# A decoder layer with 32 experts on one core: order of TensorE's work, size of the weight pieces, row fetches, front and end changed together

## What was changed

- Among the experts, TensorE does gate and up of expert i+1 between turning the hidden rows of expert i and its down matmul, and the weights are requested in that order.
- A chunk of gate and up holds one row of 8 KB for each partition (all 2048 columns of one row block) in place of two rows of 4 KB. A chunk of the down matrix takes two neighbouring rows, also 8 KB. Gate and up of a big expert therefore end together, and VectorE starts on both after the eighth chunk.
- Rows are fetched into two buffers, up to three experts ahead by the issuing loop; results have two buffers and two semaphores.
- The turns of the gate scale, the residual and the gates, done after the last expert before, are done one by one between small and tiny experts ("chores"). Zeros are stored in place of the last expert's result rows; its result goes to the tokens by a one-hot matmul, and TensorE adds the rows in PSUM.
- In the front, SyncE's stream of weights doesn't wait for the constants, the first norm is done in two halves, and the prompt's side steps of the attention stand at other places of TensorE's and ScalarE's order.

```diff
+BUFS = 5
+
+
+STORES = (NE // 2, NE // 2 - 1)
+FIRST_LATE = NE - STORES[0]
+GU_CHUNKS, DN_CHUNKS = 8, 4
+
+
+def gu_used(it, j):
+
+    if not isinstance(it, int) or it == 0:
+        return it * EXP_CHUNKS + (j + 1)
+    return it * EXP_CHUNKS - DN_CHUNKS + j + 1
+
+
+def dn_used(it, j):
+
+    if not isinstance(it, int) or it == NE - 1:
+        return it * EXP_CHUNKS + (GU_CHUNKS + j + 1)
+    return (it + 1) * EXP_CHUNKS + DN_CHUNKS + j + 1
...
-        XR = acc[:, 0, :]
+        XR = [acc[:, i, :] for i in range(2)]
+        YB = [yb, acc[:, 2, :]]
         XT = c3(carve(DT * P), P)
         HT = c3(carve(DT * P), P)
         MOE_END = cursor[0]
-        last_rows = carve(TOPK * D, last_at)
+        base = h2n
+        hT_rows = hT.rearrange("p a b -> p (a b)")
+        y_last, token_hot = hT_rows[:, 0:D], c3(hT_rows[:, D:D + NT * P], P)
+        zeros = hT_rows[:, 1536:1792]
...
-        w_dn = t["w_down"][0].rearrange("e (k p) n -> e p k n", p=P)
-
-
-        GU = [divmod(j, 4) for j in range(8)]
+        w_dn = t["w_down"][0].rearrange("e (k p two) n -> e p k (two n)", p=P, two=2)
...
-            sp.wait_ge(in_const, 16)
-            sp.wait_ge(in_c, 16 * 5)
...
-            def load_expert_chunk(it, e, j):
-
-                if not isinstance(it, int) or it:
-                    sp.wait_ge(chunks_used, (it - 1) * EXP_CHUNKS + (j + 1))
-                else:
-                    sp.wait_ge(used, NSTREAM - SLOTS + j + 1 if j < SLOTS else NSTREAM)
-                one = bass.ds(e, 1)
-                if j < 8:
-                    gu, kq = GU[j]
-                    src = w_gu[one, :, 2 * kq:2 * kq + 2, FF * gu:FF * gu + FF].rearrange("a p k n -> (a p) k n")
-                    sp.dma_start(c3(wide[:, j, :], FF), src).then_inc(expert_in[j], 16)
-                else:
-                    src = w_dn[one, :, 2 * (j - 8):2 * (j - 8) + 2, :].rearrange("a p k n -> (a p) k n")
-                    sp.dma_start(c3(wide[:, j, :], D), src).then_inc(expert_in[j], 16)
+            def load_gate_up(it, e):
+                for j in range(GU_CHUNKS):
+                    if not isinstance(it, int) or it:
+                        sp.wait_ge(chunks_used, gu_used(it - 1, j))
+                    else:
+                        sp.wait_ge(used, min(NSTREAM - SLOTS + j + 1, NSTREAM))
+                    src = w_gu[bass.ds(e, 1), :, j, :].rearrange("a p n -> (a p) n")
+                    sp.dma_start(wide[:, j, :], src).then_inc(expert_in[j], 16)
+
+            def load_down(it, e):
+                for j in range(DN_CHUNKS):
+                    if not isinstance(it, int) or it:
+                        sp.wait_ge(chunks_used, dn_used(it - 1, j))
+                    else:
+                        sp.wait_ge(used, NSTREAM)
+                    src = w_dn[bass.ds(e, 1), :, j, :].rearrange("a p n -> (a p) n")
+                    sp.dma_start(wide[:, GU_CHUNKS + j, :], src).then_inc(expert_in[GU_CHUNKS + j], 16)
 
             def load_bias(it, e):
                 if not isinstance(it, int) or it:
                     sp.wait_ge(bb_ready, it)
                 sp.dma_start(bgrow[0:1, :], t["b_gu"][0, bass.ds(e, 1), :]).then_inc(brow_in, 16)
 
-            def expert_loads(it, e):
-                load_bias(it, e)
-                for j in range(EXP_CHUNKS):
-                    load_expert_chunk(it, e, j)
-
-            expert_loads(0, 0)
+            load_bias(0, 0)
+            load_gate_up(0, 0)
+            load_down(0, 0)
             sp.wait_ge(ids_ready, 1)
-            for it in range(1, NE):
-                e = sp.value_load(eid[0:1, RANKS[it]:RANKS[it] + 1], min_val=0, max_val=NE - 1)
-                expert_loads(it, e)
+            before = 0
+            for it in range(1, NE + 1):
+                if it < NE:
+                    e = sp.value_load(eid[0:1, RANKS[it]:RANKS[it] + 1], min_val=0, max_val=NE - 1)
+                    load_bias(it, e)
+                    load_gate_up(it, e)
+                if it > 1:
+                    load_down(it - 1, before)
+                before = e
...
             sp.wait_ge(back_in, 1)
-            for i in (2, 0, 1):
-                a, n = TILES[i]
-                dst = ring[0:n, 2 * i:2 * i + 2, :].rearrange("p s c -> p (s c)") if i < 2 else last_rows[0:n, :]
-                sp.dma_start(dst, Y4[TOPK * a:TOPK * (a + n), :].rearrange("(p k) n -> p (k n)", k=TOPK)
-                             ).then_inc(back[i], 16)
-            sp.wait_ge(y_ready, 1)
-            sp.dma_start(o["y_prompt"][0, 0:P, :], acc[:, 0, :]).then_inc(y_out, 16)
-            sp.wait_ge(y_small, 1)
-            sp.dma_start(o["y_sample"].rearrange("b t n -> (b t) n"), acc[0:NSM, 2, :]).then_inc(y_out, 16)
-            sp.wait_ge(y_ready, 2)
-            sp.dma_start(o["y_prompt"][0, P:NPR, :], acc[:, 1, :]).then_inc(y_out, 16)
+            for i, (a, n) in enumerate(TILES):
+                sp.wait_ge(chunks_used, gu_used(NE - 1, 2 * i + 1))
+                sp.dma_start(wide[0:n, 2 * i:2 * i + 2, :].rearrange("p s c -> p (s c)"),
+                             Y4[TOPK * a:TOPK * (a + n), :].rearrange("(p k) n -> p (k n)", k=TOPK)).then_inc(back[i], 16)
+            for i, (a, n) in enumerate(TILES):
+                sp.wait_ge(y_ready, i + 1)
+                dst = o["y_prompt"][0, a:a + n, :] if i < 2 else o["y_sample"].rearrange("b t n -> (b t) n")
+                sp.dma_start(dst, base[0:n, i, :]).then_inc(y_out, 16)
...
-                if not isinstance(it, int) or it:
+                if not isinstance(it, int):
                     pool.wait_ge(rows_turned, it)
+                elif it > 1:
+                    pool.wait_ge(rows_turned, it - 1)
                 pool.wait_ge(info_ready, it + 1)
                 pool.sem_inc(pool_step, 1)
                 pool.indirect_dma_start(
-                    XR[:, 0:D // n], None, H2.rearrange("t (h n) -> (t h) n", h=n),
+                    XR[it % 2 if isinstance(it, int) else 0][:, 0:D // n], None, H2.rearrange("t (h n) -> (t h) n", h=n),
                     bass.IndirectOffsetOnAxis(ap=rows_of[:, at, 1:2], axis=0),
-                    bounds_check=NTOK * n - 1, oob_is_err=False).then_inc(rows_in, 16)
+                    bounds_check=NTOK * n - 1, oob_is_err=False).then_inc(rows_in[it % 2 if isinstance(it, int) else 0], 16)
...
+            for it in range(-3, NE):
+                if it + 3 < NE:
+                    fetch_rows(it + 3, (it + 3) % BUFS, WAYS[it + 3])
+                if it == -2:
+                    biases(0, 0)
+                    n_big += 1
+                if 1 <= it + 2 < NE and WAYS[it + 2] == 1:
+                    biases(it + 2, n_big)
+                    n_big += 1
+                if it + 1 == NE - 1:
+                    pool.indirect_dma_start(
+                        Y4.rearrange("t (h n) -> (t h) n", h=4),
+                        bass.IndirectOffsetOnAxis(ap=rows_of[:, (NE - 1) % BUFS, 0:1], axis=0), zeros, None,
+                        bounds_check=NTOK * TOPK * 4 - 1, oob_is_err=False).then_inc(zeroed, 16)
+                if 0 <= it < NE - 1:
+                    store_rows(it, it % BUFS, WAYS[it])
...
-                for j in pair:
-                    copies_of(j)
                 if gi == 0:
                     softplus(Z, T1, dl_ready)
                 exponentials(gi + 1)
+                for j in pair:
+                    copies_of(j)
...
+                if isinstance(it, int) and it == NE - 1:
+                    act.wait_ge(last_zeroed, 1)
+                    for g in range(4):
+                        rows = slice(CAP // 4 * g, CAP // 4 * (g + 1))
+                        last = act.activation(y_last[rows, 256 * g:256 * g + 256], PS[rows, 4, 0:256], ACT.Copy,
+                                              scale=gate_of[rows, at:at + 1])
+                    last.then_inc(y_scaled, 1)
...
+                sigmoids(it, WAYS[it])
                 if it + 1 < NE:
                     copy_turned(it + 1, WAYS[it + 1])
-                copy_result(it, it % 3, WAYS[it])
+                if it:
+                    copy_result(it - 1, (it - 1) % BUFS, WAYS[it - 1])
+                    if it - 1 in CHORE_AFTER:
+                        act_chore(*CHORE_AFTER[it - 1])
+                copies_hidden(it, WAYS[it])
+            copy_result(NE - 1, (NE - 1) % BUFS, WAYS[NE - 1])
...
+                for half in ((slice(0, 4), slice(4, DT)) if k == 0 else (slice(0, DT),)):
+                    n = half.stop - half.start
+                    chain(TT(hT[:, half, :], xT[:, half, :], rst.unsqueeze(1).to_broadcast([P, n, NTOK]), ALU.mult))
+                    if half.start:
+                        low_part_of_rows(slice(0, 4))
+                    sh = modT[:, 3 * k * DT:(3 * k + 1) * DT, :]
+                    for m in range(half.start, half.stop):
+                        last = TS(hT[:, m, 0:NPR], hT[:, m, 0:NPR], gs[:, k, m, 0:1], sh[:, m, 0:1], ALU.mult, ALU.add)
```

(196 more changed lines are left out.)

268 lines of the change are left out of this document (149 added, 119 removed).

## The program it belongs to

```python
D_MODEL = 1024; SEQ = 256; DEC_BATCH = 8; DEC_SEQ = 4; N_EXPERTS = 32; TOP_K = 4; D_FF = D_MODEL
def decoder_layer(x, c, ...):
    sh1, sc1, ga1, sh2, sc2, ga2 = adaln(c, w_ada, b_ada)      # silu(c) @ w_ada + b_ada
    h = modulate(x, g_norm1, sh1, sc1)
    q_sb, k_sb, v_sb, q_mb, k_mb, v_mb, g_sb, g_mb = project_mixer_inputs(h, pos, w_in, q_norm_g, k_norm_g)
    o_sb, o_mb = attend(q_sb, k_sb, v_sb, q_mb, k_mb, v_mb)
    x = x + ga1 * merge_branches(o_sb, o_mb, g_sb, g_mb, w_br_sb, w_br_mb, w_out)
    h2 = modulate(x, g_norm2, sh2, sc2)
    return x + ga2 * moe_ffn(h2, w_router, b_router, w_gu, b_gu, w_down, b_down)
def moe_ffn(...):
    top_logit, top_e = lax.top_k(x @ w_router + b_router, TOP_K); gate = softmax(top_logit)
    # for each expert e, on the rows xb of the tokens that chose it:
    g, u = split(xb @ w_gu[e] + b_gu[e], 2)                    # w_gu[e]: 1024 x 2048
    g = minimum(g, 7); u = clip(u, -7, 7)
    y = ((u + 1) * g * sigmoid(1.702 * g)) @ w_down[e] + b_down[e]   # w_down[e]: 1024 x 1024
    # y times the token's gate is summed over its 4 experts
```

## The kernel as it stood

| | |
|---|---|
| time, median of 3 runs | 1684.99 us (1682.88 to 1687.78) |
| profiled execution | 1689.25 us, span 1687.6 us |
| TensorE busy | 1378.4 us (82%) |
| VectorE, ScalarE, GpSimd busy | 407.9, 287.8, 305.5 us |
| moved by DMA | 547.06 MB, mean 324 GB/s |
| `wide<-in_w_gu` and `wide<-in_w_down` | 256 + 128 issues of 1024 KB |
| mean granted TensorE clock | 0.908 of full speed |

### Profiler output for the unedited kernel

How to read it: one execution, slowest core, us unless ns; L and a number is a source line. 1 busy time by engine, 2 the same in 40 slices (tenths; PEclk the granted TensorE clock), 3 DMA queues, 4 the chain that set the end, 5 groups by cost and what they waited for, 6 DMA issues and landing times.

```text
span 1687.6 us, 21658 instructions
## 1 busy us (share of the span) xinstructions
PE 1378.4 (82%) x8263; PEld 724.2 (43%) x8263; DVE 407.9 (24%) x775; ACT 287.8 (17%) x498; POOL 305.5 (18%) x289
## 2 busy tenths in 40 slices
PE   5697976787899768998989899898988989877763
PEld 2356753343589634343433434343343434322221
DVE  2256244534112442111111102111111111100006
ACT  1222443334143110100000101100010010000001
POOL 1345522231157110100101010100101010000003
PEclk9898997898899779999999999999999999986665
DMA  9663776696554738999999999999999999999963
GB/s 338 247 250 137 272 257 228 222 337 212 200 176 149 277 110 279 409 410 409 409 409 409 397 409 399 410 405 384 409 398 409 360 409 409 388 409 407 406 273 140
DMA packets 159403, 547.06 MB, mean 324 GB/s; under 512 B 14575, under 2 KB 14695, under 8 KB 155906
## 3 DMA queue, kind: packets, MB, share of 16 engines
q1 hardware_dynamic: 141856, 496.93, 76.7%
q0 software_dynamic: 16544, 45.72, 7.5%
q10 hardware_dynamic: 898, 3.01, 0.5%
HBM read 540.35 MB, written 13.63 MB: 328 GB/s over the span
## 4 chain that ended last, share of the span: by engine, by line
PE 50%; DMA 18%; SPq 17%; DVE 7%; ACT 4%; issue 3%; POOL 1%; ACTq 0%; POOLq 0%; DVEq 0%
PE PS L1488 44%; DMA wide<-in_w_gu 11%; SPq L505 9%; SPq L508 7%; PE PS L1655 4%; DMA ring<-in_w_in 3%; DMA wide<-in_w_down 2%; SPq L513 1%; DMA arena<-token_rows,rows_of 1%; ACT arena L969 1%; DMA arena<-in_x_sample 1%; PE PS L1818 1%; PE PS L1631 0%; DVE arena L1154 0%; DMA ring<-in_cache_mb_v 0%
## 5 line engine op out<-in xcount | busy, mean ns | idle before, releaser
L1488 PE MATMUL PS<-wide,arena 128*32 128x256 f32 (+2 forms) x4416 | 794.0, 509 | 93.4 <-DMA wide<-in_w_gu 55.8
L1488 PEld LDWEIGHTS PS<-wide,arena 128*32 128x32 f32 (+2 forms) x4416 | 322.9, 140 | 535.1 <-issue 328.9
L648 POOL DMA_INDIRECT choice_rows<-arena,rows_of x32 | 32.7, 1022 | 722.9 <-ACT arena L983 418.6
L582 POOL TENSOR_TENSOR WL<-ring,WL 128x1024 fp32r<-128x1024 f32 x48 | 117.9, 2467 | 147.7 <-ACT WL L725 147.6
L1488 PE MATMUL PS<-WH,WL 128*128 128x288 f32 x768 | 109.6, 305 | 13.5 <-issue 8.6
L1488 PEld LDWEIGHTS PS<-WH,WL 128*128 128x128 f32 x768 | 108.0, 197 | 17.3 <-issue 11.3
L969 ACT ACTIVATE arena<-PS 128x128 f32<-128x128 f32 (+2 forms) x64 | 24.5, 397 | 383.4 <-PE PS L1818 383.4
L725 ACT ACTIVATE WL<-ring 128x1024 fp32r<-128x1024 f32 x56 | 58.2, 1056 | 165.7 <-DMA ring<-in_w_in 97.0
L1386 DVE COPY small<-PS 128x1 f32<-128x1 f32 x32 | 5.1, 158 | 331.3 <-PE PS L1488 331.3
L1488 PE MATMUL PS<-WL,WH 128*128 128x512 f32 (+1 forms) x288 | 70.0, 402 | 17.1 <-DVE WH L1087 10.5
L1655 PE MATMUL PS<-cst,ring 128*128 128x128 f32 x512 | 65.6, 285 | 16.7 <-ACT arena L817 9.2
(11 more groups left out here) (271 smaller groups left out, 1102.0 us busy)
## 6 DMA issues: line engine op xcount, KB each, us to landing
wide<-in_w_gu SPq DMA_DIRECT2D x256, 1024.0 KB, 18.0
wide<-in_w_down SPq DMA_DIRECT2D x128, 1024.0 KB
ring<-in_w_ada SPq DMA_DIRECT2D x24, 1024.0 KB, 7.1
ring<-in_w_in SPq DMA_DIRECT2D x20, 1024.0 KB, 8.1
ring<-in_cache_sb_k SPq DMA_DIRECT2D x32, 256.0 KB, 4.8
ring<-in_cache_sb_k POOLq DMA_DIRECT2D x32, 256.0 KB, 5.6
ring<-in_cache_sb_v SPq DMA_DIRECT2D x32, 256.0 KB, 3.7
ring<-in_cache_sb_v POOLq DMA_DIRECT2D x32, 256.0 KB, 4.7
```

The source lines that it names most:

```text
L582: pool.tensor_tensor(low, raw_half(h), high.bitcast(F32), ALU.subtract).then_inc(mix_low, 1)
L648: pool.indirect_dma_start(Y4.rearrange("t (h n) -> (t h) n", h=n), bass.IndirectOffsetOnAxis(ap=rows_of[:, at, 0:1], axis=0), yb[:, 0:D // ...
L1488: return T.matmul(out, lhsT, rhs, start=start, stop=stop, skip_group_check=True)
```

## On the chip

Change in run time: -3.8%.

The kernel takes 1620.36 us (1619.32 to 1621.53) against 1685.17 us before in the same comparison: the ratio is 0.9615, 95% interval 0.9598 to 0.9632.

The account below looks back on a forecast made before the run. The prediction took the weight loads among the experts to bound the kernel. From 1685 us it took 41 for the experts, 15 for the end and 5 for the front, giving 1624 us, range 1598 to 1652.

Parts of the forecast that it names:

- The bound among the experts: Among the experts, the weight loads set the time: DMA share 1.02 at 404 and 400 GB/s, TensorE not full.
- The rate of 8 KB pieces: Expert weight loads: 8 KB pieces should raise the ceiling from 409 to about 425 GB/s, with a mean of 420.
- The experts' term: From 680 to 1630 us, about 382 MB at 420 in place of 402 GB/s: 41 us less.
- What the order is for: Among the experts, next gate and up ahead of down hides turns and hidden-row waits, keeping TensorE's pace at 91% busy.
- strongest danger: TensorE becomes the bound: 10 us exposed per 9 big experts, less about 20 slack, gives 1694 us; slower had 0.04.
- The front: Ahead of the experts, earlier w_ada requests and a halved norm: 5 us less.
- The end: After the last weights land, 32 of 47 us left: turns and last store leave, reload, three additions, scaling stay; 15 less.

## Review

### Why the predicted time was right, and which of its terms weren't

The time was forecast at 1624 us and measured at 1620.4, against 1685.2 before. That the total came so close is luck: the experts gave 16 us less than forecast and the front 28 us more, and the two misses nearly cancel. The mechanism named for the experts, the bound by the loads and the larger piece, was right.

**Main cause.** Of the 70 us between the two profiled executions 58 lie in two places. Ahead of the experts TensorE stands idle 24.7 us less, and its same matmuls take 8.0 us less (473.1 us busy at a mean granted clock of 0.89, then 465.1 at 0.91), so the first expert starts 32.7 us earlier. Among the experts the weights come in pieces of 8 KB, at 421 GB/s under a full DMA share in place of 409, and the new order of TensorE lets it keep that pace: 25.4 us. The end gives 11.9. With the pieces alone put back to 4 KB the kernel took 1642.7 us (22 more), with the order of TensorE and of the loads alone put back 1654.6 (34 more), with the attention's side steps alone put back 1639.8 (19 more), and with one wait ahead of the fifth projection alone put back 1627.7 (7 more). The first two overlap, so these don't add up to 65. No run put back the end or the deeper row fetches alone, so what these are worth by themselves isn't shown.

**The bound among the experts: right.** It was read from a DMA share of 1.02 beside a TensorE busy 87% of the time. With everything changed but the size of the pieces, the experts took 1025.1 us against 1025.4 before: a better order alone gains nothing under a full DMA share. In the middle the mean rate did rise from 402 to 405 GB/s; the edges of the phase took that back.

**The rate of 8 KB pieces: right in kind, a little high.** The forecast took it from the loads of w_ada, the modulation's weights, in the same trace (422 and 428 GB/s in windows of 4 us) and put the ceiling at 425 and the mean at 420. Measured were 421 and 417. The Trainium skill, DMA: Bandwidth & Descriptors, section "Why small descriptors are slow (HBM only)", gives about 3 cycles of overhead for each packet beside one cycle for 32 B. By that an estimate for 4 against 8 KB is 131/128 against 259/256, a gain of 1.2%; the runs show 2.9% (409 to 421 under a full share), and the measurement decides.

**The experts' term: the right sign, too large, 41 forecast and 25 measured.** The sum was 382 MB at 420 GB/s in place of 402. The long middle came close: 417 in place of 420 costs about 7 us. The rest was lost at the edges, which the sum left out. The last expert's down chunks go into the buffers that the down matmul of the expert before it frees, and in the new order that matmul stands behind the last gate and up. So they were requested one by one as TensorE freed them, and the queue ran low: 60 us at 391 and 22 us at 224 GB/s. Against 417 that is (417-391)*60 + (417-224)*22 = 5.8 MB, by estimate 14 us; before, the same reckoning against 402 for the last 18.6 us at 204 GB/s gives 9 us. The start cost a little more too: until the share was full, 13.0 MB came in 58.2 us after and 17.1 MB in 65.5 us before, which is 58.2 - 13.0/0.417 = 27 us against 65.5 - 17.1/0.402 = 23 us short of the later mean rates.

**What the order is for: right.** The forecast said that TensorE needs the next gate and up ahead of the down matmul to keep the pace. With the old order alone put back the kernel took 34 us more, and TensorE waited 103 us for VectorE where the new order waits 12.2. With 8 KB pieces in the old kernel and nothing else of the change, the time rose to 1732.7 us against 1684.4 before (ratio 1.025). The same layout with 4 KB pieces took 1733.0. An 8 KB row holds gate and up together, so VectorE starts only when both have ended. In the old order TensorE then stands still for 6.4 us in each of the 9 big experts (57.7 us against 16.4) and another 41.5 us in the smaller ones (against 6.4). It falls behind, the buffers are freed late, and the DMA share drops to 0.91. That is the mechanism that the forecast named as its strongest danger, at 10 us for each big expert; it put nothing on the smaller experts, and took off 20 us for the full buffers without a row that gives them. The waits aren't all of it: the experts took 56 us longer, 33 of them with TensorE idle and 24 the same matmuls at a lower mean granted clock (0.88 against 0.93). Where TensorE is the bound the time follows its clock: two executions of that kernel with mean clocks of 0.893 and 0.895 took 1719.5 and 1723.5 us, two with 0.879 and 0.878 took 1741.9. In the kernel as changed the wait for VectorE is 12.2 us in all. What hides it is the work that the new order puts between an expert's gate and up and the turn of its hidden rows: the turns of fetched rows and the down matmul of the expert before. The first expert has no such down matmul, and its wait alone is 6.4 of the 12.2 us.

**The front: the wrong step, 5 us forecast and 32.7 measured.** The forecast named earlier requests for w_ada and a halved norm, put 5 us on them, and put nothing on the attention. What it named gave nothing that lasted: the matmuls that start at 126.87 us before start at 126.72 after, held by the loads and splits of w_in in both. What gained lay in waits of TensorE that the trace of before shows and the forecast left out: 8.6 us ahead of the fifth projection, and two of 9 us in the attention. This is the row of before for the latter, from 208 to 375 us:

```profile
PE PS L1631 <- DVE arena L1172: 17.8, 2, 9.0
```

Line 1631 turns the prompt's attention weights, and TensorE reached it before VectorE had masked them, with other matmuls behind it that needed nothing. Moved two to four half steps later the turn doesn't wait. With the old places alone put back the first expert started 22.1 us later and the kernel took 19.5 us more; with the old wait of the projections, 7.2 and 7.3. That leaves about 3 of the 32.7 us, which no run isolates, and starts of the same front differ by 5 us between executions. The two waits explain only half of the 22.1 us. TensorE stands idle 11.3 us longer with them, less than their 17.2, because with the new places it waits 13.7 us for cache loads where it waited 3.2. The other 10.8 us are the same matmuls at a mean granted clock of 0.89 in place of 0.91. Why the clock was lower with the waits in place isn't separated from chance.

**The end: about right, 15 us forecast and 11.9 measured; the path was another.** From the landing of the last weights the forecast left 32 us of 47; measured were 35.8 (1581.85 to 1617.6). The turns, the last store and VectorE's additions left the path. The forecast read those additions at 5.4 us a piece, which is the longest of them (1.2 to 5.4 us in the chain of waits of before). It kept the reload and three additions of pairs on the path and gave TensorE's part no price. In fact TensorE alone sets the end, 28.3 us without a wait, and the reload and the additions of pairs run beside it; only VectorE's last scaling and addition come after. The granted clock was 0.55 and 0.60 from 1580 to 1600 us, between its two levels of 1.2 and 2.4 GHz, after a stretch in which it was busy 11 of 22 us. The 12 matmul records for the biases took 10.73 us and the 12 for the last rows, partly at full clock, 6.98. No run tests the end by itself.

### What to carry to other kernels

A larger DMA piece is worth having only where the loads are the bound, and its layout can move the bound: ask what else the piece now holds together, and who waits for the whole of it. Here the piece was worth 22 us with the new order, and its layout cost 48 us in the old kernel. For a sum over a whole kernel, list the waits of the busiest engine in every stage, also in those that the change seems only to touch: a side step that is reached a few microseconds too early blocks all that stands behind it. And once TensorE is the bound, read its granted clock beside its waits.

### What the runs showed of the hardware that was not expected

- A DMA request holds SyncE for longer when its pieces are smaller. These are the rows for gate and up of before and of after (shortest, median and longest ns of one request):

```profile
L505 SPq DMA_DIRECT2D wide<-in_w_gu x256: 367/2194/5742, 541.2 to 1612.0; - x128
```

```profile
L533 SPq DMA_DIRECT2D wide<-in_w_gu x256: 328/353/6136, 509.6 to 1535.0; - x128
```

  The median is 2194 ns with 4 KB pieces and 353 with 8 KB for the same megabyte. The kernel after with 4 KB pieces has 2196 ns again, and the old kernel with 8 KB pieces 333. The median time from issue to landing of these requests is 18.0 us before and 23.5 after, so more megabytes were under way; with 8 KB pieces in the old kernel it is 18.1. Why a request takes longer to issue isn't shown.

- VectorE slows down beside GpSimd, but not always. In the end of the kernel before VectorE did the same two additions twice (timeline: start, length):

```profile
1662.04 6.64 POOL L682 TENSOR_TENSOR arena<-arena 32x2048 f32<-32x2048 f32 x1 [17.95 <-DVEq L1472]
1662.05 2.29 DVE L1476 TENSOR_TENSOR ring<-ring 128x2048 f32<-128x2048 f32 x1 [0.15 <-DVE arena L1471]
1664.37 5.40 DVE L1477 TENSOR_TENSOR ring<-ring 128x1024 f32<-128x1024 f32 x1
...
1676.47 4.20 DVE L1476 TENSOR_TENSOR ring<-ring 128x2048 f32<-128x2048 f32 x1
1680.70 1.23 DVE L1477 TENSOR_TENSOR ring<-ring 128x1024 f32<-128x1024 f32 x1
```

  The second addition took 5.40 us beside an addition of GpSimd and 1.23 alone. The first took 4.20 us beside a later addition of GpSimd (1675.32 to 1678.52) and 2.29, no longer than alone, at the start of line 682; spans on GpSimd are rough. The Trainium skill, SBUF — State Buffer, section "Who interferes with whom", says that a VectorE instruction with two inputs in SBUF contends with a GpSimd instruction that reads SBUF; this trace agrees for the 5.40 and the 4.20 us and shows no cost for the 2.29. A slowed addition ends as if it had begun only when GpSimd was done: 1.1 us after the end of line 682, where it takes 1.23 alone, and 2.1 us after 1678.52, where it takes 2.29. Whether GpSimd was slowed too isn't shown, as none of its additions of this size ran alone.

- At a full DMA share the rate was not constant. In the kernel after it went from 420 GB/s (800 to 1000 us) to 410 (1300 to 1400 us) and was back at 419 from 1400 to 1500; with 4 KB pieces from 409 (700 to 900 us) to 400 to 403 (1200 to 1500 us). What causes it is open.
